# Three-pass latent expansion, column-grouped window scores and the last cache copies placed elsewhere in an eight-core decoder layer

## What was changed

The latents are kept as a high and a low fp32r part, and keys and values are expanded from them in three passes; wv becomes a split piece of 1024 columns and wk is taken from the split copy that was there already. All eight copies are issued by piece cv1. The window scores of the four head pairs go to four column groups of 32, and the transposes that follow become matmuls that sum the four groups. Attention unit 3 is turned later, and two splits move to other pages.

```diff
-PIECES += [("wkv", 2048, False)] + ...
+PIECES += [("wvt", 1024, True)] + ...
-COPIES = {"qs0": 3, "cv1": 1, "pg3": 4}
+COPIES = {"qs0": 3, "wkt": 3, "cv0": 1, "cv1": 1}
...
+# VectorE; latents_lo(0) stands behind cqLo, latents_lo(1) behind lTnLo, then one more next_lo()
+v.tensor_tensor(latLo[:, c, :], B(f"lT{c}")[:, :], latHi[:, c, :].bitcast(F32), ALU.subtract)
...
-ins = mm(b[:, :], latT[:, c, t * P:(t + 1) * P], wkv[:, z, c, :], ...)
+hi, lo = latHi[:, c, t * P:(t + 1) * P], latLo[:, c, t * P:(t + 1) * P]
+if kind == "va":
+    ins = passes(b[:, :], hi, lo, "wvt", c * W, W, c == 0, c == KC - 1)
+else:
+    mm(b[:, :], hi, wkHi[:, c, 0:W], ...)
+    mm(b[:, :], lo, wkHi[:, c, 0:W], ...)
+    ins = mm(b[:, :], hi, wkLo[:, c, 0:W], ...)
...
-for c in range(HP):
-    for i, n in enumerate((512, NW * P - 512)):
-        ins = mm(B(f"sw{i}")[0:HQ, 0:n], qX[:, HP + c, :], ring[...], start=(c == 0), stop=(c == HP - 1))
-turned(3)
+for i, n in enumerate((512, NW * P - 512)):
+    for c in range(HP):
+        ins = mm(B(f"sw{i}")[c * HQ:(c + 1) * HQ, 0:n], qX[:, HP + c, :], ring[...], start=True, stop=True)
...
-values(3)                      # ahead of page 0
+turned(3)                      # ahead of page 0; values(3) follows page(0)
...
-    ins = turn(b[:, t * HQ:(t + 1) * HQ], SW[:, t * P:(t + 1) * P])
+    ins = mm(b[:, t * HQ:(t + 1) * HQ], SW[:, t * P:(t + 1) * P], cols(C_DH, HQ), start=True, stop=True)
...
-if i in (2, 4, 9):             # ScalarE splits among the pages; VectorE: (2, 4, 10)
+if i in (4, 7, 9):             # VectorE: (4, 7, 10)
...
-projected(B("wo0"), (0, 1), 0, 0)
-out_squares("sA", 2)
-end("wo0", projected(B("wo0"), (2, 3), 0, 0))
+out_squares("sA", 2)           # ahead of the wait for the turned output
+end("wo0", projected(B("wo0"), (0, 1, 2, 3), 0, 0))
```

More of the change, by code:

```diff
@@ L68 @@
 PIECES += [(f"qb{i}", 2 * QL, True) for i in range(3)]
-PIECES += [("wkv", 2048, False)] + [(f"ck{i}", 2 * NW * P, False) for i in range(2)] + [("wkt", 1024, False)]
+PIECES += [("wvt", 1024, True)] + [(f"ck{i}", 2 * NW * P, False) for i in range(2)] + [("wkt", 1024, False)]
 PIECES += [(f"pt{i}", 2048, True) for i in range(2)]
@@ L104 @@
 UNITS += ["cqT", "lT0", "lT1", "lTn", "kTn", "kT0", "kT1", "qb0", "qb1", "kT2", "kT3", "qsT", "ex1", "va0", "va1", "S0", "va2", "va3", "S1", "T0"]
-UNITS += ["kn0", "kn1", "T1", "ex0", "ex2", "S2", "kn2", "kn3", "qx", "T2", "S3", "qA0", "qA1", "sw0", "sw1", "T3"]
-UNITS += ["qa", "rp0", "rp1", "rp2", "rp3", "nw"]
+UNITS += ["kn0", "kn1", "T1", "ex0", "ex2", "S2", "kn2", "kn3", "qx", "T2", "S3", "qA0", "qA1", "sw0", "sw1"]
+UNITS += ["qa", "rp0", "rp1", "rp2", "rp3", "nw", "T3"]
 PAGE_STEPS = {0: ["KT0", "KT1"], 1: ["wT", "KT2"], 2: ["KT3", "KT4"], 3: ["KT5", "KT6"], 4: ["KT7", "mT1"], 5: ["S4"],
@@ L111 @@
     UNITS += [f"pa{i}", f"pb{i}"] + PAGE_STEPS.get(i, [])
-UNITS += ["pan", "pbn", "S6", "S7", "sB", "woB0", "mT0", "mB0", "oAl", "T6", "den0", "T7", "oAT", "wo0", "sA", "wo1", "fT0", "g0", "fT1", "u0"]
+UNITS += ["pan", "pbn", "S6", "S7", "sB", "woB0", "mT0", "mB0", "oAl", "T6", "den0", "T7", "oAT", "sA", "wo0", "wo1", "fT0", "g0", "fT1", "u0"]
 for n in range(1, len(FF)):
@@ L115 @@
 UNITS += [f"hT{len(FF) - 1}", "pT0", "pp0", "pT1", "pp1", "pg0", "pg1"]
-ENDS = {"ks1": "ks4", "lk1": "lk4", "cq1": "cq0", "cr0": "cq1", "qs1": "qs", "vs1": "vs4", "qb2": "qb1", "wkv": "kn3", "wkt": "qa",
+ENDS = {"ks1": "ks4", "lk1": "lk4", "cq1": "cq0", "cr0": "cq1", "qs1": "qs", "vs1": "vs4", "qb2": "qb1", "wvt": "va3", "wkt": "qa",
         "ck1": "sw1", "pt0": "pb7", "pt1": "pb15", "cv1": "oB", "pl1": "oAl", "wo1": "wo1", "pp0": "pp1", "pg3": "pg1"}
@@ L175, in build @@
         kA = at("kA", [P, NT, H, QK], o_x + 6144 * 4)
-        latT = at("latT", [P, KC, SEQ], o_x + 9216 * 4)
+        latHi, latLo = (at(n, [P, KC, SEQ], o, F32R) for n, o in (("latHi", o_x + 9216 * 4), ("latLo", o_x)))
         out, sg = at("out", [P, D], o_x + 4096 * 4), at("sg", [P, 2, 512], o_x + 5120 * 4)
@@ L242, in build @@
         rt = at("rt", [P, 2, 5 * H * 16], o_sw)
-        SW = at("SW", [HQ, NW * P], o_sw)
+        SW = at("SW", [P, NW * P], o_sw)
         es4 = at("es4", [P, 2, 4, HQ], o_sw)
@@ L272, in build @@
         w_hi, w_lo, used = sem("weights_hi"), sem("weights_lo"), sem("piece_used")
-        x_hi, x_lo = sem("x_hi"), sem("x_lo")
+        x_hi, x_lo, lat_hi = sem("x_hi"), sem("x_lo"), sem("latents_hi")
         full, free = [sem(f"bank_full{i}") for i in range(8)], [sem(f"bank_free{i}") for i in range(8)]
@@ L569, in _ @@
                 wait_full(act, f"lT{c}")
-                act.activation(latT[:, c, :], B(f"lT{c}")[:, :], ACT.Copy).then_inc(free[bank(f"lT{c}")], 1)
+                act.activation(latHi[:, c, :], B(f"lT{c}")[:, :], ACT.Copy).then_inc(lat_hi, 1)
             wait_full(act, "lTn")
@@ L585, in _ @@
             window_keys((0, 1))
+            next_hi()
             for i in range(2):
@@ L632, in _ @@
             turned(2)
+            exp(3)
             act.wait_ge(sums, summed("kn"))
             rms_root("kn", nkn[:, :], nkn[:, :], NOPE)
-            exp(3)
             for i in range(2):
@@ L642, in _ @@
                 wait_full(act, f"sw{i}")
-                act.activation(SW[:, i * 512:i * 512 + n], B(f"sw{i}")[0:HQ, 0:n], ACT.Copy).then_inc(free[bank(f"sw{i}")], 1)
-            turned(3)
+                act.activation(SW[:, i * 512:i * 512 + n], B(f"sw{i}")[:, 0:n], ACT.Copy).then_inc(free[bank(f"sw{i}")], 1)
             wait_full(act, "qa")
@@ L721, in _ @@
             next_hi()
+            out_root("sA", 0)
             next_hi()
-            out_root("sA", 0)
             next_hi()
@@ L924, in values @@
                 ins.then_inc(at_pv, 1)
-            wkv = ring[:, slot("wkv"), :].rearrange("p (z c n) -> p z c n", z=2, c=KC)
             def decompress(kind, tiles):
-                z = ("kn", "va").index(kind)
                 for t in tiles:
@@ L933, in decompress @@
                     for c in range(KC):
-                        ins = mm(b[:, :], latT[:, c, t * P:(t + 1) * P], wkv[:, z, c, :], start=(c == 0), stop=(c == KC - 1))
+                        hi, lo = latHi[:, c, t * P:(t + 1) * P], latLo[:, c, t * P:(t + 1) * P]
+                        if kind == "va":
+                            ins = passes(b[:, :], hi, lo, "wvt", c * W, W, c == 0, c == KC - 1)
+                        else:
+                            mm(b[:, :], hi, wkHi[:, c, 0:W], start=(c == 0), stop=False)
+                            mm(b[:, :], lo, wkHi[:, c, 0:W], start=False, stop=False)
+                            ins = mm(b[:, :], hi, wkLo[:, c, 0:W], start=False, stop=(c == KC - 1))
                     end(f"{kind}{t}", ins)
@@ L945, in _ @@
             end("ex1", mm(begin("ex1")[0:HQ, :], rep, qsS[0:RQ, :], start=True, stop=True))
-            wait_piece(pe, "wkv")
+            wait_weights("wvt")
             for c in range(KC):
@@ L956, in _ @@
             turned(0)
+            pe.wait_ge(wk_lo, 1)
             decompress("kn", (0, 1))
@@ L985, in _ @@
                 begin(f"sw{i}")
-            for c in range(HP):
-                name = f"ck{c // 2}"
-                wait_piece(pe, name)
-                for i, n in enumerate((512, NW * P - 512)):
+            for i in range(2):
+                wait_piece(pe, f"ck{i}")
+            for i, n in enumerate((512, NW * P - 512)):
+                for c in range(HP):
                     off = c % 2 * NW * P + i * 512
[L991 to L998, removed]
+                    ins = mm(B(f"sw{i}")[c * HQ:(c + 1) * HQ, 0:n], qX[:, HP + c, :], ring[:, slot(f"ck{c // 2}"), off:off + n], start=True, stop=True)
+                    if i == 1 and c == 1:
+                        ins.then_inc(used, 1)
+                end(f"sw{i}", ins)
             wait_piece(pe, "wkt")
@@ L1022, in _ @@
             end("nw", ins)
-            values(3)
+            turned(3)
             def page(i):
@@ L1105, in out_squares @@
                 end(unit, ins)
-            pe.wait_ge(wk_lo, 1)
             wait_evacuated(pe, "qa")
@@ L1113, in _ @@
                 if i == 0:
+                    values(3)
                     pe.wait_ge(kn_n, NT)
@@ L1433, in _, with latents_lo @@
             next_lo()
+            def latents_lo(c):
+                v.wait_ge(lat_hi, c + 1)
+                v.tensor_tensor(latLo[:, c, :], B(f"lT{c}")[:, :], latHi[:, c, :].bitcast(F32), ALU.subtract).then_inc(free[bank(f"lT{c}")], 1)
             recip_of("cq", rc[0:RQ, 2:3])
@@ L1445, in _ @@
             v.tensor_tensor(cqLo[:, :, :], cqT[:, :, :], cqHi[:, :, :].bitcast(F32), ALU.subtract).then_inc(cq_lo, 1)
+            latents_lo(0)
             next_lo()
@@ L1449, in _ @@
                             ALU.subtract).then_inc(free[bank("lTn")], 1)
+            latents_lo(1)
+            next_lo()
             next_lo()
@@ L1508, in _ @@
             masked(3)
+            probs(3)
             recip_of("kn", nkn[:, :])
@@ L1511, in _ @@
```

(5 more changed lines are left out.)

## What the kernel has to compute

```python
kv = (latent @ w_kvb).reshape(..., H_A, 64 + 64)       # latent 512 x 256, w_kvb 256 x 1024
k_nope, v = rmsnorm(kv[..., :64], g_kn), kv[..., 64:]
...
# sample tokens, window heads: dilated keys of a 2048-row cache
s = einsum('bqhd,bqnhd->bhqn', q, K[:, idx]) * 64 ** -0.5
...
swa_k_sample = concatenate([cache_swa_k, k_new])[:, -2048:]   # and the same for v
...
h = h + mixed @ w_o
h = h + (silu(f @ w_gate) * (f @ w_up)) @ w_down
y = h + sigmoid(rmsnorm(h, g_ple) @ w_ple_gate + b) * (p @ w_ple_proj)
```

## Baseline

| what | value |
|---|---|
| median of 3 runs | 339.1 us |
| profiled execution | 339.35 us; span of its slowest core 337.6 us |
| spans of the eight cores | 331.9 to 337.6 us, granted clock 0.976 to 0.989 |
| TensorE busy | 305.8 us (91% of the span) |
| VectorE, ScalarE busy | 219.5 us, 211.1 us |
| mean DMA busy share, 105 to 120 / 120 to 135 / 135 to 150 us | 0.21 / 0.46 / 0.76 |
| mean DMA busy share, 255 to 300 / 320 to 324 / 324 to 328 / 328 to 332 / 332 to 338 us | 0.99 / 1.03 / 0.98 / 0.53 / 0.02 |
| GB/s, 292 to 300 / 300 to 308 / 308 to 316 us | 340 / 315 / 155 |
| last matmul, last sum into the output tile | start 323.38 us; 326.23 us for 0.69 us |
| TensorE waits for VectorE before a page's scores (L1039) | 1.5 us in one wait |

### Its profile

How to read it: one execution, slowest core, us unless ns; L and a number is a source line. 1 busy time by engine, 2 the same in 40 slices (tenths; PEclk the granted TensorE clock), 3 DMA queues, 4 the chain that set the end, 5 groups by cost and what they waited for, 6 DMA issues and landing times.

```text
span 337.6 us, 4470 instructions; the slowest of 8 cores (331.9 to 337.6 us)
## 1 busy us (share of the span) xinstructions
PE 305.8 (91%) x1759; PEld 215.0 (64%) x1759; DVE 219.5 (65%) x252; ACT 211.1 (63%) x304; POOL 42.9 (13%) x54
## 2 busy tenths in 40 slices
PE   0899999999999999999899997999999999999730
PEld 0678899888886344698669464555666686655410
DVE  1660478940787536426667695979988979977640
ACT  3557788133885558559545759495966679665610
POOL 0000310000022444324434010000000000000000
PEclk9999999999999999989999999999999999999985
DMA  7999995996995126777989979999999999999991
GB/s 177 317 321 324 319 323 198 241 167 143 226 318 182 51 58 203 233 186 225 286 225 257 252 201 265 289 305 331 346 324 342 343 333 334 339 346 216 158 169 69
DMA packets 14805, 83.88 MB, mean 248 GB/s; under 512 B 2487, under 2 KB 2500, under 8 KB 7232
## 3 DMA queue, kind: packets, MB, share of 16 engines
q1 hardware_dynamic: 12528, 78.14, 78.8%
q0 software_dynamic: 1968, 5.16, 5.7%
q10 hardware_dynamic: 288, 0.28, 0.4%
HBM read 82.95 MB, written 9.01 MB: 272 GB/s over the span
## 4 chain that ended last, share of the span: by engine, by line
PE 68%; DMA 12%; DVE 8%; ACT 6%; issue 2%; SPq 1%; DVEq 0%; ACTq 0%
PE ps L803 15%; PE ps L805 15%; PE ps L804 15%; DMA ring<-in_wst 12%; PE ps L934 4%; PE ps L793 4%; DVE ringLo L1338 3%; PE ps L1039 2%; PE ps L1040 2%; PE ps L1041 2%; PE ps L991 2%; ACT moreHi L486 2%; PE ps L922 2%; ACT ringHi L486 1%; PE ps L902 1%
## 5 line engine op out<-in xcount | busy, mean ns | idle before, releaser
L1338 DVE TENSOR_TENSOR ringLo<-ring,ringHi 128x2048 fp32r<-128x2048 f32 (+2 forms) x27 | 58.2, 2160 | 25.1 <-ACT ringHi L486 25.1
L803 PE MATMUL ps<-ringHi,xHi 128*128 128x512 f32 (+2 forms) x144 | 52.6, 366 | 9.7 <-DVE ringLo L1367 9.2
L486 ACT ACTIVATE ringHi<-ring 128x2048 fp32r<-128x2048 f32 (+2 forms) x27 | 48.7, 1809 | 15.9 <-PE ps L805 10.7
L804 PE MATMUL ps<-ringHi,xLo 128*128 128x512 f32 (+2 forms) x144 | 52.0, 361 | 0.0
L805 PE MATMUL ps<-ringLo,xHi 128*128 128x512 f32 (+2 forms) x144 | 51.9, 361 | 0.0
L803 PEld LDWEIGHTS ps<-ringHi,xHi 128*128 128x128 f32 x144 | 27.4, 190 | 14.8 <-DVE ringLo L1367 9.2
L1338 DVE TENSOR_TENSOR ringLo<-ring,moreHi 128x2048 fp32r<-128x2048 f32 x12 | 27.4, 2287 | 5.2 <-ACT moreHi L486 5.2
L804 PEld LDWEIGHTS ps<-ringHi,xLo 128*128 128x128 f32 x144 | 27.5, 191 | 3.8
L805 PEld LDWEIGHTS ps<-ringLo,xHi 128*128 128x128 f32 x144 | 27.4, 190 | 3.9
L805 PE MATMUL ps<-ringLo,fHi 128*68 128x512 f32 (+1 forms) x68 | 25.9, 380 | 0.0
L486 ACT ACTIVATE moreHi<-ring 128x2048 fp32r<-128x2048 f32 x12 | 22.9, 1905 | 4.0 <-DMA ring<-in_wst 4.0
(11 more groups left out here) (324 smaller groups left out, 614.0 us busy)
## 6 DMA issues: line engine op xcount, KB each, us to landing
ring<-in_wst SPq DMA_DIRECT2D x34, 1024.0 KB, 12.4
more<-in_wst SPq DMA_DIRECT2D x14, 1024.0 KB, 11.6
out_o_ck<-in_ck SPq DMA_DIRECT2D x4, 1022.0 KB, 11.5
out_o_cv<-in_cv SPq DMA_DIRECT2D x4, 1022.0 KB, 32.4
ring<-in_wst SPq DMA_DIRECT2D x5, 768.0 KB, 6.6
xt<-in_xtok SPq DMA_DIRECT2D x4, 512.0 KB, 20.5
xRaw<-in_xT SPq DMA_DIRECT2D x3, 640.0 KB, 13.0
ring<-in_wst SPq DMA_DIRECT2D x2, 896.0 KB
```

Source lines behind the costliest of these rows:

```text
L486: act.activation(high(name, 0, n), raw(name, 0, n), ACT.Copy).then_inc(w_hi, 1)
L803: mm(out, hi, wpart(name, 0, c0, n), start=first, stop=False)
L804: mm(out, lo, wpart(name, 0, c0, n), start=False, stop=False)
L1338: v.tensor_tensor(low(name, 0, n), raw(name, 0, n), high(name, 0, n).bitcast(F32), ALU.subtract).then_inc(w_lo, 1)
```

## A guess before measuring

It took TensorE, never idle from 105 to 145 us, to bound attention, and DMA at 0.99 load the feed-forward stage. 339.1 - 6.5 (tail) - 4 (attention) = 328.6 us; range 324.5 to 333.5 us in 8 cases of 10.

## On the chip

The kernel now needs 1.1% less time.

The changed kernel takes 335.73 us (median of 4 runs, 335.34 to 336.06) where the kernel before, run beside it, takes 339.5 us (338.49 to 340.22, 4 runs): a ratio of 0.989, 95% interval 0.986 to 0.992. On another chip, where the kernel before took 337.51 us, the same kernel took 335.33 us, a ratio of 0.994 (0.991 to 0.997). The prediction was 328.6 us, so the kernel became faster by a third of what was forecast (3.8 us of 10.5 us), and by a fifth on the other chip (2.2 us), and the time lies above the range. Some executions of a kernel are several per cent slower on one die; the medians count them, the ratios compare only the others.

The account below looks back on a forecast made before the run.

Parts of the forecast that it names:

- the tail: End of the program: without four copies behind the last weights it ends earlier and weights land sooner, together -6.5 us.
- the attention stretch: From 105 to 145 us, TensorE never idle: cheaper expansion and window scores, less added work, net -6 us, 4 us counted.
- The unit costs: Attention: expansion product 0.69 us instead of 0.91 us, 16 products -3.4 us; window scores near 2 us instead of 6.13, -4 us.
- VectorE's added work: Before the window queries, VectorE has 2.6 us more to do; they are needed near 106.4 us: +1.5 us of stall.
- net -6 us: Attention stretch: sum of expansion, window scores, replaced transposes, moved splits and VectorE's stall, before the feed-forward stage's limit.
- 4 us were let through: Of the attention stretch's net -6 us, 4 us reach the end past the feed-forward stage.
- The feed-forward stage: Stage loaded at 0.99 of the DMA engines, so only 4 us of attention's net -6 us pass through it.
- The copies may delay a gather a little: The 4 MB of copies go where DMA was 0.21 to 0.46 busy; a possible gather delay, given no size.
- about 1 us for the matmuls in place of the transposes: Attention: the matmuls that replace the transposes add about 1 us.
- a wait of 1.5 us that was to go: Attention: the moved splits give back perhaps 1.5 us.

## Looking back

### Why the prediction was wrong: the tail came in sum as forecast, the attention stretch gave nothing

The main cause of the measured outcome is the end of the program. With four 1 MB copies from HBM to HBM no longer issued behind the last weight piece, the time from the issue of the last output store to the end fell from 9.9 us to 3.5 us on the mean core. Everything else together cost 2.4 us: the last store is issued at 328.0 us instead of 325.6 us. The difference, 4.0 us, is about the measured gain (339.5 to 335.73 us, 3.8 us). Three runs show that the copies carry it. The kernel before with nothing but their placement changed has a ratio of 0.992 (0.988 to 0.995). The changed kernel with the old placement has 1.003 (1.0005 to 1.005), no gain at all. And when the four copies behind the last weight piece are then left out altogether, the time falls by 5.2 us (338.74 to 333.52 us) with the last store issued as late as with them.

**The tail, forecast at 6.5 us: right in sum by luck, wrong in its parts.** The forecast had 4.2 us behind the last store and 2.3 us of TensorE waits for weights that the copies slowed. Measured were 6.4 us and 0.6 us (from the first wv product to the last matmul: 121.7 us before, 121.1 us after). The waits for weights were in the main those of one core: that stretch took 123.3 us in the core that was read, and 121.4 to 121.5 us in the seven others. Behind the last sum the forecast left 2.5 us for the store to land, an estimate that no run shows, and 4 us more, which in the kernel before lay between the landing of the last copy and the end. Together they were to be 6.5 us; the store with all that follows took 3.4 to 3.8 us. The two errors are of opposite sign and nearly cancel.

**The unit costs: nearly right.** A product of the expansion was put at 0.69 us in three passes instead of 0.91 us, and took 0.74 us with the start of each group of four counted in, so the 16 products gave 2.7 us and not 3.4 us. The window scores in column groups were put near 2 us and took 1.71 us instead of 6.20 us. The Trainium skill, "TensorE: Matmul & The Clock Gate", section "Why this matters for your kernels", has a factor of 2.38 for three column tiles of 32 side by side; the trace has 3.6 for four (6.20 by 1.71 us).

**VectorE's added work, forecast at 1.5 us of stall: the size came, the mechanism was another.** The forecast had TensorE wait for window queries that VectorE makes later. TensorE waited 1.8 us, but near 100 us, for the PSUM bank of the latents, which now stays taken until VectorE has subtracted.

**The step that failed is "net -6 us" for the attention stretch, of which 4 us were let through. In its place the output projection was reached 3.1 us later than before (the wv product at 203.4 us instead of 200.3 us), and the last store went out 2.4 us later.** The forecast took the feed-forward stage to be what swallows the gain. From the wv product to the last matmul the kernel gave even 0.6 us back; the gain was gone before. The expansion and the window scores had won 7.2 us; against them stood the 1.8 us at the latents and what follows here in three parts:

- *The gather.* "The copies may delay a gather a little" was named without a price. The copies filled the DMA engines (share 0.92 to 0.98 from 105 to 150 us in the slowest core, before 0.21 to 0.76), the last gather of the first pages piece took 17.5 us there, and ScalarE waited for it in all eight cores, 0.6 to 4.1 us; before, in none. TensorE's wait behind it was 3.8 us on the mean core with the moved copies and 1.9 us with the old placement, so 1.9 us are the copies' and 1.9 us are ScalarE's own split of that piece ahead of its copy of the window scores. The first page started 2.5 us earlier than before without the copies' delay and 0.7 us earlier with it. The Trainium skill, "DMA: Bandwidth & Descriptors", section "Queues, rings and completion order", says that each DMA engine round-robins between the queue rows that have work. No run here shows the order inside an engine. What the runs show is that the gathers, issued by GpSimd, and the copies, issued by SyncE, take time from each other: with four copies left out ScalarE waited for no gather in any core, and the last store went out 1.6 us earlier.
- *The page stage.* Only two of its terms were in the sum, about 1 us for the matmuls in place of the transposes and a wait of 1.5 us that was to go. That wait stayed (1.3 us), and the stage grew from 41.9 us to 46.0 us, with the copies in the old place as well (45.9 us). Read from the trace: 1.7 us of a new wait ahead of the prompt scores, since the split of wo2 now stands in VectorE's queue ahead of the subtraction of the greatest window score; 0.9 us for the matmuls in place of transposes (1.48 us against 0.55 us to the next instruction); 0.6 us for the value products of attention unit 3, which only moved into the stage. With the old wait 0.2 us shorter that makes 3.0 us of the 3.2 us by which the stage is longer at full clock (44.5 us by the line over the cores, against 41.3 us). The other 0.9 us are the clock's, the next point.
- *The clock.* It was not in the sum either. With the old placement too, TensorE idles for about 2 us near 137 us, where it had never idled before, and the granted clock stands at 0.50 from there on, for 6.8 us in seven cores and 3.4 us in one; before, four of eight cores lost none. In the page stage each us at the lower level cost 0.42 to 0.45 us, read over the eight cores, and the mean core spent 3.6 us of the stage at it instead of 1.5 us: about 0.9 us more. Just ahead of the stage, from the first rotary scores to the first page, TensorE took 3.3 us, against 2.1 us in the four cores that had kept their clock and 2.4 us on the mean core before; about 1 us of that is the clock too, an estimate, since two pieces of work changed places there. Why the clock fell in some cores and not in others stays open.

Taken together: -7.2 us won, +1.8 us at the latents, +3.8 us at the gather and its split, +1.5 us of waits among the pages, +0.9 us for the matmuls in place of transposes and about +2 us for the clock make +2.8 us; measured were +3.1 us.

Putting the two splits back took the 1.7 us wait away and left the time where it was (ratio 0.995, 0.993 to 0.997, against 0.994, 0.991 to 0.997, of the changed kernel on the same chip), because the pieces that they split then had not landed. What one order saves, the late transfers charge in the other: TensorE's old wait among the pages grew from 1.3 us to 1.5 to 2.9 us.

### What to carry to other kernels

Ask of a bulk transfer that nothing needs what it costs in each place. Here four copies cost 5.2 us behind the last needed load, where the program waits for them, and about 1.6 us of TensorE's path in half-idle DMA time through which a gather had to pass. The second place is the better one, but idle share is not free if a small transfer in it stands one queue away from the busiest engine. When a block on the bounding engine is shortened, follow the next two releases of each other engine (which piece, which queue position, which bank) before counting the saving; here 4.5 us were saved in the window scores, the first page score 10 us later was only 0.7 us early, and the last one was 3.4 us late. And take waits and landmarks from all cores, not from the slowest: a wait seen in one of eight is not in the sum.

### What the runs showed of the hardware that was not expected

The granted clock fell to half (0.50) also in the kernel before, where TensorE shows no idle time ahead of the fall. Core 0 of it (stretch in us and its length; busy us and count of TensorE, its weight load, VectorE, ScalarE and GpSimd; granted clock, DMA share, GB/s):

```profile
120.00:130.00 10.00, 10.00 (x51) 3.99 (x51) 3.71 (x10) 5.28 (x12) 4.98 (x5) 1.00 0.20 55
130.00:143.00 13.00, 13.00 (x121) 7.27 (x117) 8.82 (x12) 9.78 (x16) 5.84 (x5) 1.00 0.58 177
143.00:150.00 7.00, 7.00 (x64) 6.51 (x61) 0.98 (x3) 2.23 (x8) 1.00 (x2) 0.51 0.95 239
```

What runs ahead of the fall are the window scores with 32 columns of the array and many products of 32 columns. "Busy" by the records is therefore no assurance of the clock. Nor do these instructions decide it alone, since cores 1, 3, 4 and 5 ran the same and lost none. The stage of page scores took 43.5 us in core 0, with 4.7 us of it at the lower level, and 41.3 us in each of the four cores that kept the clock. In this stretch the fall hit four of eight cores in the kernel before, two of eight in the kernel before with only the copies moved, and all eight in each run whose window scores were in column groups, with TensorE idle there for 1.6 us or more.

The four copies from HBM to HBM kept the DMA engines as busy as weight loads did and moved half as much: share 1.01 and 168 GB/s from 320 to 328 us in core 2 of the kernel before, when the last weight piece had landed, against share 0.99 and 339 GB/s from 285 to 300 us.
